# New weight tables for the row schedule of a two-layer encoder step: where in a superstep the rows of expert_u and expert_v are taken

**Profile.** One profiled execution on the slowest core, in us unless ns is written; L12 is line 12 of the kernel. 1 busy time (PEld: TensorE's weight loads), 2 busy tenths in 40 slices (PEclk: granted clock), 3 DMA queues, 4 the chain that ended last, 5 costly groups with the idle time before them and its releaser, 6 DMA issues.

```text
span 3487.3 us, 23572 instructions
## 1 busy us (share of the span) xinstructions
PE 2358.2 (68%) x7198; PEld 782.3 (22%) x7198; DVE 2170.0 (62%) x5644; ACT 269.5 (8%) x515; POOL 2158.2 (62%) x2184
## 2 busy tenths in 40 slices
PE   7223786567875864588978366658798755766598
PEld 6211222121211221122312122212232212111122
DVE  3897288866666776635467776863626777645500
ACT  3000100100000000001100100000010000000000
POOL 0455667756766565667567656666756665666665
PEclk9656898789987977799989688779899977977699
DMA  6589798989899899997898999999789989999998
GB/s 238 217 309 344 269 355 333 380 335 367 335 370 373 316 367 412 410 410 291 308 366 313 376 331 386 351 359 366 284 312 355 361 333 346 367 376 387 368 380 326
DMA packets 331593, 1201.35 MB, mean 344 GB/s; under 512 B 40898, under 2 KB 41290, under 8 KB 329418
## 3 DMA queue, kind: packets, MB, share of 16 engines
q0 software_dynamic: 313344, 1140.99, 86.6%
q1 hardware_dynamic: 17034, 49.94, 3.8%
q10 hardware_dynamic: 1088, 8.91, 0.6%
HBM read 1188.82 MB, written 10.87 MB: 344 GB/s over the span
## 4 chain that ended last, share of the span: by engine, by line
POOL 22%; DVE 20%; another core or an unknown queue 19%; issue 17%; PE 15%; DMA 5%; ACT 2%; ACTq 0%; DVEq 0%; POOLq 0%
POOL rows L591 22%; PE acc L990 9%; DVE rows L1436 8%; DVE work L1165 3%; DMA rows<-in_expert_v,idsT 3%; DMA rows<-in_expert_u,ids 2%; PE psB L933 1%; PE psA L805 1%; DVE work L1251 1%; DVE work L1244 1%; DVE work L1241 1%; DMA w_in_sb<-in_w_in 1%; DVE work L1285 1%; DVE work L1291 1%
## 5 line engine op out<-in xcount | busy, mean ns | idle before, releaser
L990 PE MATMUL acc<-rows,strip 128*32 128x512 f32 x4352 | 1573.5, 648 | 542.8 <-DMA rows<-in_expert_v,idsT 347.9
L591 POOL DMA_INDIRECT rows<-in_expert_v,idsT x1088 | 1102.2, 1013 | 658.2 <-issue 256.5
L1436 DVE CUSTOM_DVE_ANT_0 rows<-rows,psH 128x1024 f32<-128x1024 f32 x1088 | 1288.7, 1219 | 354.3 <-DMA rows<-in_expert_u,ids 239.3
L591 POOL DMA_INDIRECT rows<-in_expert_u,ids x1088 | 1054.9, 970 | 655.7 <-issue 318.3
L990 PEld LDWEIGHTS acc<-rows,strip 128*32 128x32 f32 x4352 | 351.9, 114 | 1658.8 <-issue 1079.6
L1165 DVE SCALAR_TENSOR_TENSOR work<-zbuf,chan,work 128x128 f32<-128x128 f32 (+1 forms) x870 | 217.2, 327 | 21.7 <-DVE work L1165 17.5
L805 PE MATMUL psA<-w_out_sb,hT 128*128 128x512 f32 x320 | 159.0, 639 | 26.5 <-ACTq L668 23.6
L1443 DVE TENSOR_TENSOR x_out<-acc,x_out 128x1024 f32<-128x1024 f32 (+1 forms) x10 | 12.2, 1220 | 258.2 <-PE acc L990 179.1
L933 PE MATMUL psB<-w_q_sb,hT 128*128 128x512 f32 x288 | 138.7, 631 | 41.7 <-remote 38.1
L841 PE MATMUL psB<-w_in_sb,hT 128*128 128x512 f32 x288 | 140.0, 637 | 27.3 <-issue 24.2
L858 PE MATMUL psA<-w_in_sb,hT 128*128 128x512 f32 x288 | 139.1, 633 | 0.0
(11 more groups left out here) (184 smaller groups left out, 1354.9 us busy)
## 6 DMA issues: line engine op xcount, KB each, us to landing
rows<-in_expert_u,ids POOLq DMA_INDIRECT x1088
rows<-in_expert_v,idsT POOLq DMA_INDIRECT x1088
w_in_sb<-in_w_in ACTq DMA_DIRECT2D x4, 2176.0 KB, 26.8
w_in_sb<-in_w_in SPq DMA_DIRECT2D x4, 2176.0 KB, 34.8
w_out_sb<-in_w_out SPq DMA_DIRECT2D x2, 4096.0 KB
w_q_sb<-in_w_q SPq DMA_DIRECT2D x2, 4096.0 KB
x_out<-x_mid SPq DMA_DIRECT2D x10, 512.0 KB
x_mid<-x_mix SPq DMA_DIRECT2D x8, 512.0 KB
```

The lines of the kernel that those rows point to most:

```text
L591: nc.gpsimd.indirect_dma_start(out=rows[:, j, :], out_offset=None, in_=table[:, :], in_offset=bass.IndirectOffsetOnAxis(ap=index, axis=0))\
L990: last = nc.tensor.matmul(acc[LS * a:LS * (a + 1), half:half + 512], strip[:, first:first + LS], rows[:, at % RING, half:half + 512], star ...
L1436: nc.vector.tensor_tensor_reduce(rows[:, j, :], rows[:, j, :], psH[:, :], 1.0, 0.0, ALU.mult, ALU.add, dots[:, r:r + 1]).then_inc(s_free[j ...
```

**Starting point.**

| what | value |
|---|---|
| median of 3 runs | 3481.23 us |
| profiled execution, its time / its span | 3489.29 us / 3487.3 us |
| TensorE matmuls busy | 2358.2 us (68%) |
| VectorE busy | 2170.0 us (62%) |
| GpSimd busy (issuing the gathers) | 2158.2 us (62%) |
| ScalarE busy | 269.5 us (8%) |
| gathers (queue q0) | 1140.99 MB, 86.6% of the 16 DMA engines |
| mean DMA rate over the span | 344 GB/s |
| mean granted TensorE clock | 0.839 |

**Reference program.**

```python
def peer(h, w_q, sub_keys, expert_u, expert_v):
    q = (t @ w_q).reshape(T, PEER_HEADS, 2, PEER_DHALF)
    s = jnp.einsum('thpd,hpnd->thpn', q, sub_keys)
    ts, ti = lax.top_k(s, PEER_TOPK)
    cand_s = (ts[:, :, 0, :, None] + ts[:, :, 1, None, :]).reshape(...)
    best_s, best_j = lax.top_k(cand_s, PEER_TOPK)
    ids = jnp.take_along_axis(cand_i, best_j, axis=-1)
    gates = jax.nn.softmax(best_s, axis=-1)
    act = jax.nn.gelu(jnp.einsum('td,thkd->thk', xb, expert_u[idb]), approximate=False)
    return jnp.einsum('thk,thkd->td', gtb * act, expert_v[idb])
```

**Change tried.** Only the tables change, and the function that reads the u weights (it now looks for an own list of the superstep). Rows of `expert_u` of a prompt item end with tick 22 instead of 25 (`U_END` 24 instead of 26); ticks 4 to 7 get a smaller share of them and ticks 1 to 3, 8 to 22 a larger one. Rows of `expert_v` of the prompt item before run up to tick 25, with a weight of 6 or 8 in the two query ticks; rows of the item's own coefficients start at tick 28 instead of 29. Supersteps 1, 3, 5, 6 and 8 use `V_FEW` (no v rows in ticks 0 to 3 and 12 to 23), supersteps 2 and 9 `V_MANY`. Two loads and sums of `x_out` move from tick 15 to tick 27.

```diff
-U_WEIGHT = [0, 5, 5, 6, 7, 7, 7, 7, 1, 1, 1, 1, 2] + [5] * 11 + [7, 7, 0, 0] + [0] * 14
+U_WEIGHT = [0, 8, 8, 8, 5, 5, 5, 5, 2, 2, 2, 2, 3] + [7] * 10 + [0] * 19
+U_FIRST = [0, 5, 5, 6, 7, 7, 7, 7] + [0] * 34
+U_FEW = [0, 11, 11, 10] + [0] * 38
+U_OWN = {0: U_FIRST, 4: U_FEW, 7: U_FEW}
 V_WEIGHT = [4, 3, 3, 2, 3, 3, 3, 3, 6, 7, 7, 7, 6] + [2] * 11 + [3, 3, 3, 5] + [5] * 11 + [3, 3, 3]
 
 V_FIRST = [0] * 8 + [11, 17, 12, 12, 8, 5, 5, 3, 3, 3, 8, 3, 3, 3, 3, 3, 11, 11, 4] + [9] * 12 + [0, 0, 1]
-V_ALONE = [2, 3, 3, 3, 3, 3, 3, 3, 11, 17, 12, 12, 8, 4, 4, 2, 1, 1, 7, 1, 2, 1, 1, 1, 11, 11, 3] + [10] * 12 + [0, 0, 1]
-V_OWN = {0: V_FIRST, 4: V_ALONE, 7: V_ALONE}
-
-U_END = [8, 26, 26, 26, 8, 26, 26, 8, 26, 26]
+V_ALONE = [2, 2, 2, 2, 4, 4, 4, 4, 11, 17, 12, 12, 8, 4, 4, 2, 1, 1, 7, 1, 2, 1, 1, 1, 11, 11, 3] + [10] * 12 + [0, 0, 1]
+V_LATE = [3] + [5] * 11 + [3, 3, 3]
+V_FEW = [0] * 4 + [2] * 4 + [3] * 4 + [0] * 12 + [6, 6, 0] + V_LATE
+V_MANY = [0] * 4 + [4] * 8 + [2] * 12 + [8, 8, 0] + V_LATE
+V_OWN = {0: V_FIRST, 1: V_FEW, 2: V_MANY, 3: V_FEW, 4: V_ALONE, 5: V_FEW, 6: V_FEW, 7: V_ALONE, 8: V_FEW, 9: V_MANY}
+
+U_END = [8, 24, 24, 24, 8, 24, 24, 8, 24, 24]
...
-V_PLAN = {0: [(10, 42, 0, 0, 96)], 1: [(0, 25, 0, 96, 128), (29, 42, 1, 0, 56)],
-          2: [(0, 25, 1, 56, 128), (29, 42, 2, 0, 56)],
-          3: [(0, 25, 2, 56, 84), (25, 35, 2, 84, 128)], 4: [(0, 42, 3, 0, 128)],
-          5: [(1, 14, 4, 0, 32), (29, 42, 5, 0, 56)],
-          6: [(0, 25, 5, 56, 84), (25, 35, 5, 84, 128)], 7: [(0, 42, 6, 0, 128)],
-          8: [(1, 14, 7, 0, 32), (29, 42, 8, 0, 56)], 9: [(0, 25, 8, 56, 128), (29, 42, 9, 0, 48)],
+V_PLAN = {0: [(10, 42, 0, 0, 96)], 1: [(0, 26, 0, 96, 128), (28, 42, 1, 0, 56)],
+          2: [(0, 26, 1, 56, 128), (28, 42, 2, 0, 56)],
+          3: [(0, 26, 2, 56, 84), (27, 35, 2, 84, 128)], 4: [(0, 42, 3, 0, 128)],
+          5: [(1, 26, 4, 0, 32), (28, 42, 5, 0, 56)],
+          6: [(0, 26, 5, 56, 84), (27, 35, 5, 84, 128)], 7: [(0, 42, 6, 0, 128)],
+          8: [(1, 26, 7, 0, 32), (28, 42, 8, 0, 56)], 9: [(0, 26, 8, 56, 128), (28, 42, 9, 0, 48)],
           10: [(0, 42, 9, 48, 128)]}
...
-          ("sum", 3, (4, 10), (5, 0)), ("sum", 4, (5, 8), (5, 15)), ("sum", 5, (6, 10), (6, 36)),
-          ("sum", 6, (7, 10), (8, 0)), ("sum", 7, (8, 8), (8, 15)), ("norm", 5, (9, 2), (9, 4)),
+          ("sum", 3, (4, 10), (5, 0)), ("sum", 4, (5, 8), (5, 27)), ("sum", 5, (6, 10), (6, 36)),
+          ("sum", 6, (7, 10), (8, 0)), ("sum", 7, (8, 8), (8, 27)), ("norm", 5, (9, 2), (9, 4)),
...
     def u_at(n, tick):
-        return [("u", n, r) for r in share(U_WEIGHT, 0, U_END[n], 0, picks(n), tick)] if 0 <= n < ITEMS else []
+        return [("u", n, r) for r in share(U_OWN.get(n, U_WEIGHT), 0, U_END[n], 0, picks(n), tick)] if 0 <= n < ITEMS else []
```

More of the change, by code:

```diff
@@ L152, in taken_at @@
             return u_at(n, tick)
-        return [("u", 0, r) for r in share(U_WEIGHT, 0, U_END[0], TAKEN, KPICK, tick)]
+        return [("u", 0, r) for r in share(U_OWN[0], 0, U_END[0], TAKEN, KPICK, tick)]
     def v_at(n, tick):
```

**Effect.** The kernel now needs 0.77% more time.

The changed kernel takes 3511.31 us (median of 10 runs, 3500.91 to 3517.38) against 3485.38 us for the kernel before, measured beside it: ratio 1.0077, 95% interval 1.0062 to 1.0093. It is slower by 26 us.

A forecast was written before the change was run, and what follows sets the result against it. The prediction took the stream of gathered rows to bound the kernel wherever the ring of 13 buffers drains fast enough. A gain of 35 us less a loss of 14 us gave 21 us less, 3460 us, range 3405 to 3525 us.

The forecast's parts named there:

- a gain of 35 us beside the projections: Beside projections and convolution, fewer rows let the mixer's chain run ahead: 5 us back in each of seven supersteps.
- a loss of 14 us in the query ticks: In the query ticks v rows replace u rows: net loss of 2 us in each of seven supersteps.
- the way there: Query-tick v rows drain the ring slower, 6 to 8 us in seven supersteps: 3520 us; slower by over 0.5%, chance 0.26.
- the price of a v row: In the query ticks, 0.70 us each on TensorE (16.90 us for 24 rows); some nine more cost 6 us.
- a loss of 12 us: Some six 15 us windows beside projections and convolution lose about 12 us; a third to a half comes back.
- The wait behind the queries: After the queries the ring is full and GpSimd stands for 14.35 us; this was to stay.
- TensorE's own wait for the queries' copies: After the queries TensorE waits 15.18 us for their copies while the ring fills; no gain was counted from it.
- The forecast's bound of 2510 us: All 2176 rows at full rate, 13 rows starting in 15 us or 1.15 us each, need about 2510 us.

**Why the prediction missed.**

The forecast was 3460 us, 0.7% faster, by a gain of 35 us beside the projections and a loss of 14 us in the query ticks, with 3405 to 3525 us as its range. The kernel took 3511.31 us against 3485.38 us, ratio 1.0077 (1.0062 to 1.0093): inside the range and on the wrong side. The forecast had named the way there, that v rows in the query ticks drain the ring more slowly than VectorE's u rows did, for 3520 us; but it priced that at 6 to 8 us in each of seven supersteps, where the runs showed it in two.

**The main cause.** In supersteps 5 and 8 the change puts 12 v rows of a sample item between the query matmuls. All tokens of a sample item add into the same 32 partitions of `acc`, and their matmuls then run one after another: four rows took 7.05 us. (A row is one gather of 128 x 1024 numbers; it takes two matmuls and leaves four matmul records, 4352 for 1088 rows.) Four rows of a prompt item, which add into four groups of 32 partitions in turn, took about 1.94 us. The query stretches of the two supersteps became full of TensorE's work (38.9 of 40 us in superstep 5, where it had been 17.9 of 37), the ring of 13 buffers stood full, and the gathers fell from 354 to 229 GB/s in the one and from 355 to 186 in the other. With the sample rows of the changed kernel spread over four groups (their sums left in four pieces, the rows and matmuls the same), it took 0.9992 of the kernel before (0.9975 to 1.0008), and the two stretches fell from 40 us each to 27 and 26 us. The same edit in the kernel before changed nothing (1.0001), so the cost arises from that place. The new lists of these two supersteps alone, put into the kernel before, made it 1.0039 (1.0019 to 1.0060).

The Trainium skill, page "TensorEngine Tiling (Array Packing)", section "Tiling Modes", says that tiles of the array work independently of each other and may load weights and multiply at the same time; the section "Overview" of that page puts the gain at a dimension of 32 or less at up to four times. The trace agrees: 7.05 us against 1.94 us for 16 matmul records of one shape is 3.6 times.

**The step that failed: the price of a v row.** The forecast took 0.70 us on TensorE for every v row, from a stretch read as 24 rows in 16.90 us, and so 6 us for some nine more of them. The stretch holds 48 matmul records, which are 12 rows: 1.41 us each. And that was about the pace at which rows landed (one is 0.524 MB, 1.27 us at the full rate of 412 GB/s), not TensorE's own. In the query ticks of the changed kernel twelve sample rows took 21.8 us of TensorE, 1.8 us each, and twelve prompt rows 8.0 us, 0.67 us each. That 0.70 is near the price of a prompt row there is luck; for sample rows it was 2.6 times too low, and nothing in the forecast told the two kinds apart. The loss in the query ticks was accordingly mis-sized and misplaced: the forecast had 2 us in each of seven supersteps. By what the gathers lost against their full rate it was 1.7 us in superstep 1 (6.4 against 4.7) but 12.6 and 16.8 us in supersteps 5 and 8, 29 us in those two against 4 us forecast for them.

**The gain beside the projections: right in kind, counted too often.** The forecast had 5 us in each of seven supersteps. Superstep 2 gave 4.2 us (16.7 to 12.5) and superstep 5 gave 5.2 us (17.4 to 12.2), as expected in size, though by two errors that cancel: the forecast took a third to a half of a loss of 12 us, and it was a quarter to a third of 17 us. Superstep 3 could give little of the kind, since it lost only 54 x (1 - 382/412) = 3.9 us there before. With supersteps 4, 5, 7 and 8 on their old lists, the rest of the change measured 0.9972 (0.9950 to 0.9995), a gain of about 10 us (5 us between the medians).

**What the forecast left out: supersteps 4 and 7.** It put them at nothing, without a reason. They take only 32 u rows, and the change presses them from ticks 1 to 7 into ticks 1 to 3. In superstep 4, 22 of them now stand ahead of the scaling that the projections wait for, where 7 did with the old lists (25.1 us against 8.0 us on VectorE). The gathers were near full rate there already (408 GB/s before, 395 after), so the time was not used, and the rows were missing later, beside projections and convolution (281 to 244 GB/s). With these two supersteps alone on their old lists the changed kernel came from 1.0077 to 1.0036 (1.0022 to 1.0050), 14 us.

**The wait behind the queries.** The forecast kept the 14.35 us for which the ring stood full after the queries. In superstep 5 of the changed kernel it is 8.50 us, but stands of 6.24, 2.81 and 2.81 us lie ahead of it, between the groups of sample rows. In superstep 1, with prompt rows, the one stand of 14.35 us became three of 3.55, 3.81 and 6.51 us: nearly the same sum. The forecast also didn't foresee that TensorE's own wait for the queries' copies would go: in superstep 5 it fell from 18.81 to 0.93 us. ScalarE makes these copies after the GELU of the last u rows, and the u rows now end before the queries; that this is the reason is argued from the order of the work and not tested. It won little, since the gathers had run at 354 GB/s over that stretch.

**A bound that was misread.** The forecast's bound of 2510 us for all 2176 rows at full rate counted the 13 gathers that started in a window of 15 us. By the 412 GB/s of that window a row takes at least 1.27 us, and all rows at least 2770 us. The sum of the forecast didn't use it.

**What stays open.** The four supersteps put back together gave 37 us (1.05%), the two pairs alone 14 us each; the intervals, about 0.2% each way, allow a plain sum, and whether the rest is more than that wasn't settled. The losses of single stretches are each from one profiled execution. And no kernel was run that spreads the sample rows over four groups and then adds the four pieces up, so what a complete repair would take is open.

**What to carry to other kernels.**

The price of a unit of work is read where its engine is the limit: a group of matmuls with DMA waits in and around it gives the pace of the landings, and here that pace (1.41 us a row) hid that one kind of row costs 3.6 times as much as the other (1.76 us against 0.49 us, in groups of four). Before that, count how many records one unit of work leaves in the trace: here a row left four, and not two. Before work of one shape is moved into a stretch that an engine must pass in series, look at where each unit writes: rows that share 32 partitions of the result queue up, rows that alternate between groups do not. And in a schedule of gathers, rows are worth something only in stretches that have room in the DMA rate; rows moved into a stretch already at full rate delay what comes behind them and leave a hole where they were.

**What the runs showed of the hardware.**

A float32 matmul of this kernel leaves two records in the trace (4352 for 1088 rows of two matmuls each). Sixteen such records, of eight matmuls with 128 x 32 weights and 512 columns, took 7.05 us when all wrote the same 32 partitions and 1.94 us when the four rows wrote four different groups of 32. Two rows in two groups took 1.92 us, as long as four rows in four groups, so the two matmuls of a row seem to run one after another within their group, though they write different columns; no run tested that by itself. The granted clock over these stretches was 0.92 to 0.96. The group's mean in the page (648 ns before, 630 ns after) shows nothing of it: single records last longer than the 0.44 us (7.05 / 16) at which they follow each other even within one group. What shows it is the start of the next group. The low granted clock told little here: the query stretch had 0.73 before and 0.95 after, and was the slower one after.
